# A decoder block on one core: the first projection section in another order, and the causal mask added by VectorE

## The chip, the core and the metric

The kernel runs on one core of one Trainium2 chip. The metric is the device time of one execution in microseconds (us); lower is better. The core's engines work side by side and meet at semaphores only: TensorE (PE; its weight loads are the rows PEld), VectorE (DVE), ScalarE (ACT), GpSimd (POOL) and SyncE (SP), whose queue issues the transfers from HBM.

## The reference

One hybrid decoder block over 256 tokens of 1024 features, all in float32:

```python
xn = rmsnorm(x, norm_mix)
z = xn @ w_in                      # 1024 x 8192: B_A, C_A, X_A, Q, K, V, G_A, G_B
branch_a = (bg * causal_dwconv(cg * xa, conv_a_w)) @ w_out_a
qh = rmsnorm(heads(q), q_norm)     # 8 heads of 128
kh = rmsnorm(heads(k), k_norm)
branch_b = attention(qh, kh, heads(v)) @ w_out_b   # one block of 256 keys: plain causal softmax
x = x + (sigmoid(ga) * branch_a + sigmoid(gb) * branch_b) @ w_o
u = causal_dwconv(rmsnorm(x, norm_ffn) @ w_up, ffn_conv_w) + ffn_conv_b
x = x + (silu(u[..., :D_FF]) * u[..., D_FF:]) @ w_down     # D_FF = 2816
```

With 256 tokens the block-sparse attention has one block, so every query sees the keys up to its own position, and the mask is the causal one.

## The kernel before

**Products in three passes.** Float32 operands are split in two fp32r numbers, a high part (a rounded copy that ScalarE makes) and a low part (the difference, which VectorE makes). TensorE then does high times high, high times low and low times high. Weights come as a stream of 1 MB units, 128 partitions of 2048 numbers, into `raw` with four slots (L75). ScalarE writes `w_hi` from `raw` (L304, or L317 for a quarter of a unit), VectorE writes `w_lo` (L536, L544), TensorE multiplies (L852 to L854 where tokens are the output's rows, L871 and L873 where features are), and the slot is loaded again (L239).

**The first section, Q.** Four units: the projection's 1024 output columns in two halves c = 0, 1, and the 1024 input features in eight tiles k, four to a unit, so units 0 and 1 hold half 0 and units 2 and 3 half 1. One k tile of one half is a quarter of a unit: 128 x 512 numbers, 256 KB. The first twelve quarters are loaded, split and used one by one, unit 3 as a whole (L234, `split_hi(3, ...)`, `split_lo(3, 4)`). The transposed input `xT` comes in five parts (L219 to L221): k tile 0 with the norm's weights (132 KB), k tile 1 (128 KB), then pairs of k tiles (256 KB each). All these transfers are issued by SP in the order of L223 to L234. Each x tile is scaled by the norm's weights and split as well (L326 on ScalarE, L563 on VectorE). TensorE takes half 0 with all eight k tiles first, then half 1, and per k tile and token tile t the three passes; each k tile of a half is six matmuls of 128x512 that wait, ahead of the first, for the low parts of both operands. That makes 96 such matmuls. The section's sums stay in four banks, `zb`.

**The row scale.** The norm's 1/rms is applied to the results, so its sum of squares isn't needed first: ScalarE squares all of xT (L334), VectorE sums over k (L575, one reduction that reads 128x2048), TensorE sums over the partitions (`total_x`, L902, after unit 2), VectorE and GpSimd turn that into `rx` (L578, L282), VectorE writes `diag` (L552), TensorE broadcasts it (L885, after the last product of the section). ScalarE then scales the banks into `qkv` (L353) and squares them (L359); the next section (K, of the same form) may write a bank again only when its squares are taken (`qk_squared`), and needs the low part of its own units.

**Ahead of it** TensorE multiplies ones by ones nine times (L892, `keep_busy(WARM_UPS)`); each of these fp32 products shows as two matmuls.

**Attention.** Eight heads, one for each of the units 12 to 19 of the gates' projections. In such a step TensorE does `turn_qk`, half of the unit (`feature_tile`), the head's scores (L953 to L956), turns the probabilities of the head before (L963), does the other half and weighs the values (L971, L972). The scores of one head lie in one bank: 256 columns for queries 128 to 255, 128 for queries 0 to 127. The mask is a product as well: an identity times a bf16 mask (L954, L956) is accumulated onto the two diagonal blocks. VectorE takes the row maxima from the bank (L647, L648), scales them (L650), and ScalarE takes the exponentials from the bank with the row sums (L394, L396). VectorE normalises them (L655 to L658). The order of work on every engine is written out by hand; each engine does its list in order.

## Time and profile before

| | |
|---|---|
| runs (3) | 463.4, 463.7 and 464.33 us, median 463.7 us |
| the profiled execution | 463.67 us, its span 461.7 us |
| TensorE (PE) busy | 455.5 us, 99% of the span |
| VectorE (DVE) busy | 357.8 us, 77% |
| ScalarE (ACT) busy | 258.0 us, 56% |
| moved from and to HBM | 84.76 MB, mean 184 GB/s |
| the chain that ended last | PE 82%, DVE 11%, ACT 3%, DMA 2% |

The profile is of one execution; its times are us from the start of the span. The span leaves out 1.97 us of the execution's own time. A row of the timeline has its start, its duration, the engine and the line, what is written from what, the shapes, how many instructions were merged, and in brackets how long the engine was idle just before and what released it. A matmul's duration holds its way through the array, so matmuls overlap: in a run of them the distance between two starts, and not the duration, is what one costs.

### The profile page before, as it was taken

To read this page: it belongs to the slowest core of one execution; us is meant where nothing else is said; L and a number is where in the kernel's file an instruction comes from. 1 tells how busy PE (TensorE), PEld (TensorE's weight loads), DVE (VectorE), ACT (ScalarE), POOL (GpSimd) and SP (SyncE) were. 2 spreads that over 40 slices of the span, in tenths; PEclk is the share of its full clock that TensorE was granted. 3 is DMA by queue.
4 is the path that set the end of the run, shared out by engine and by line. 5 is a ranking of instruction groups with operands and counts; after the bars stand their busy time and mean duration, and the time that the engine had idled before them with its cause. 6 is when DMAs were issued, how large, how long until landed. Compare 5 with 4: busy or idle time off the path is not lost.

```text
span 461.7 us, 6685 instructions
## 1 busy us (share of the span) xinstructions
PE 455.5 (99%) x2430; PEld 391.8 (85%) x2430; DVE 357.8 (77%) x465; ACT 258.0 (56%) x318; POOL 11.9 (3%) x21
## 2 busy tenths in 40 slices
PE   8999999999999999999999999999999999999997
PEld 7788888888888888888888788888888888888885
DVE  4869674878776579868788578989989888988874
ACT  5767654554553746346445337658665655656631
POOL 1000040000000000000000020000000000000000
PEclk9999999999999999999999999999999999999999
DMA  7965955343435445544776254246565555556102
GB/s 248 395 243 219 358 186 182 99 175 104 170 98 190 165 187 183 182 166 160 283 285 241 94 182 181 93 136 239 228 217 182 182 182 187 188 180 219 44 0 91
DMA packets 14561, 84.76 MB, mean 184 GB/s; under 512 B 1616, under 2 KB 2000, under 8 KB 5072
## 3 DMA queue, kind: packets, MB, share of 16 engines
q1 hardware_dynamic: 14544, 84.53, 50.9%
q8 instruction: 11, 0.18, 0.2%
q14 instruction: 6, 0.05, 0.0%
HBM read 83.47 MB, written 1.05 MB: 183 GB/s over the span
## 4 chain that ended last, share of the span: by engine, by line
PE 82%; DVE 11%; ACT 3%; DMA 2%; SPq 1%; issue 1%; ACTq 0%
PE bank L871 33%; PE bank L873 17%; PE bank L852 9%; PE bank L853 9%; PE bank L854 9%; DVE w_lo L536 4%; ACT w_hi L304 2%; DMA raw<-stream 2%; DVE qkv L625 1%; DVE qkv L690 1%; DVE gates L575 1%; SPq L217 1%; PE bank L944 1%; PE bank L971 1%; PE bank L953 1%
## 5 line engine op out<-in xcount | busy, mean ns | idle before, releaser
L871 PE MATMUL bank<-acts,w_hi 128*128 128x512 f32 (+1 forms) x800 | 202.5, 394 | 0.2 <-DVE qkv L625 0.2
L536 DVE TENSOR_TENSOR w_lo<-raw,w_hi 128x2048 fp32r<-128x2048 f32 x74 | 169.1, 2289 | 35.2 <-ACT w_hi L304 34.9
L871 PEld LDWEIGHTS bank<-acts,w_hi 128*128 128x128 f32 x800 | 144.1, 189 | 26.8 <-DVE qkv L625 0.4
L304 ACT ACTIVATE w_hi<-raw 128x2048 fp32r<-128x2048 f32 x74 | 141.2, 1913 | 24.6 <-PE bank L854 14.4
L873 PEld LDWEIGHTS bank<-acts,w_lo 128*128 128x128 f32 x800 | 109.4, 190 | 8.1
L873 PE MATMUL bank<-acts,w_lo 128*128 128x256 f32 (+1 forms) x800 | 111.8, 282 | 0.0
L852 PE MATMUL bank<-w_hi,acts 128*128 128x512 f32 x216 | 85.8, 397 | 1.6 <-DVE w_lo L544 1.5
L853 PE MATMUL bank<-w_lo,acts 128*128 128x512 f32 x216 | 84.9, 393 | 0.0
L854 PE MATMUL bank<-w_hi,acts 128*128 128x512 f32 x216 | 84.8, 393 | 0.0
L852 PEld LDWEIGHTS bank<-w_hi,acts 128*128 128x128 f32 x216 | 41.1, 190 | 10.9 <-DVE w_lo L544 2.2
L854 PEld LDWEIGHTS bank<-w_hi,acts 128*128 128x128 f32 x216 | 41.0, 190 | 8.9
L853 PEld LDWEIGHTS bank<-w_lo,acts 128*128 128x128 f32 x216 | 41.1, 190 | 7.9
L790 DVE SCALAR_TENSOR_TENSOR gates<-qkv,prm,gates 128x255 f32<-128x255 f32 (+1 forms) x88 | 36.8, 478 | 1.7 <-ACT gates L475 1.7
L384 ACT ACTIVATE qkv<-bank 128x512 f32<-128x512 f32 x20 | 11.9, 593 | 42.3 <-PE bank L873 42.3
L475 ACT ACTIVATE gates<-qkv,prm 128x256 f32<-128x256 f32 x44 | 24.0, 594 | 9.5 <-DVE qkv L779 9.3
L625 DVE TENSOR_TENSOR qkv<-bank,qkv 128x512 f32<-128x512 f32 x20 | 13.8, 688 | 11.5 <-ACT qkv L384 11.5
L466 ACT ACTIVATE qkv<-bank 128x512 f32<-128x512 f32 x22 | 13.1, 595 | 16.7 <-PE bank L873 16.5
L487 ACT ACTIVATE acts<-gates 128x512 fp32r<-128x512 f32 x10 | 6.3, 632 | 22.5 <-DVE gates L796 22.5
L777 DVE TENSOR_TENSOR qkv<-bank,qkv 128x512 f32<-128x512 f32 x22 | 15.1, 687 | 2.8 <-ACT qkv L466 2.8
L779 DVE TENSOR_TENSOR qkv<-qkv,r_row 128x512 f32<-128x512 f32 x22 | 15.2, 692 | 0.8
L370 ACT ACTIVATE qkT<-bank,prm 128x256 f32<-128x256 f32 x8 | 3.8, 474 | 18.2 <-PE bank L944 18.2
L481 ACT ACTIVATE gates<-gates 128x256 f32<-128x256 f32 x22 | 8.9, 405 | 5.5 <-DVE gates L790 5.4
(102 smaller groups left out, 260.7 us busy)
## 6 DMA issues: line engine op xcount, KB each, us to landing
raw<-stream SPq DMA_DIRECT2D x74, 1024.0 KB, 4.8
raw<-stream SPq DMA_DIRECT2D x12, 256.0 KB, 6.5
x_tok<-x SPq DMA_DIRECT2D x4, 256.0 KB, 6.0
out<-qkv SPq DMA_DIRECT2D x4, 256.0 KB, 2.1
qkv<-xT SPq DMA_DIRECT2D x3, 256.0 KB, 6.2
qkv<-norm_ffn SPq DMA_DIRECT2D x1, 512.0 KB, 6.9
qkv<-xT SPq DMA_DIRECT2D x1, 132.0 KB, 2.5
qkv<-xT SPq DMA_DIRECT2D x1, 128.0 KB, 3.3
```

The costliest lines, as they stand in the source:

```text
L304: act.activation(w_hi[:, slot, :], raw[:, slot, :], ACT.Copy).then_inc(hi_ready, 1)
L475: act.activation(y_up[:, u, g, :], up_sc[:, u, g, :], ACT.Identity, scale=prm[:, bass.ds(col * 3 + (PC_FW + 2), 1)], bias=prm[:, bass.ds(c ...
L536: dve.tensor_tensor(w_lo[:, slot, :], raw[:, slot, :], w_hi[:, slot, :].bitcast(F32), ALU.subtract).then_inc(lo_ready, 1)
L625: dve.tensor_tensor(into, high_part(feature_banks(n)), into, ALU.add).then_inc(unit_taken, 1)
L777: dve.tensor_tensor(up_sc[:, u, :, :], high_part(up_pairs[u]), up_sc[:, u, :, :], ALU.add).then_inc(up_taken, 1)
L779: dve.tensor_tensor(up_sc[:, u, :, :], up_sc[:, u, :, :], r_row[:].rearrange("p (a t) -> p a t", a=1).to_broadcast([P, 2, SEQ]), ALU.mult) ...
L790: dve.scalar_tensor_tensor(out=y, in0=up_sc[:, u, g, 0:SEQ - shift], scalar=w, in1=y, op0=ALU.mult, op1=ALU.add).then_inc(signal, 1)
L852: pe.matmul(out_, st(0), mv(0), start=start, stop=False)
L853: pe.matmul(out_, st(0), mv(1), start=False, stop=False)
L854: return pe.matmul(out_, st(1), mv(0), start=False, stop=stop)
L871: pe.matmul(pair[:, a, :], weight_tile(0, k), operand(k, slice(0, 2 * SEQ)), start=k == 0, stop=False)
L873: last = pe.matmul(pair[:, a, SEQ:2 * SEQ], weight_tile(1, k), operand(k, slice(0, SEQ)), start=False, stop=k == KT - 1)
```

## The change

- The twelve quarters become sixteen, in the order of `FIRST`: both halves of k tiles 0, 1 and 2, then k tiles 3 to 7 of half 0, then k tiles 3 to 7 of half 1. Loads, splits and products follow it.
- The loads: the first xT part is issued from ScalarE's queue, the others by SP behind the quarters of `FIRST`.
- TensorE waits for the high parts before a quarter's first two matmuls, for the low part of x before the next two, and for the low part of the weights before the last two; the token tile is now the inner loop.
- The squares are summed over k by three additions of halves (VectorE, in place) in place of the reduction.
- Where ScalarE waits for `rx` in the first section: behind the split of the next section's unit 0, and no longer ahead of it.
- 11 warm-up products in place of 9.
- The causal mask is a float32 tile `mask` (128 zeros, 128 with the diagonal block). VectorE adds it to the scores while it takes the row maximum and writes the masked scores to `probs`; ScalarE's exponentials read them there. TensorE's two mask products per head are gone, and its scores of a head wait for the maxima of the head before, no longer for its exponentials.

```diff
-WARM_UPS = 9
+WARM_UPS = 11
-QUARTERS = 12
+FIRST = [(k, c) for k in range(3) for c in range(2)] + [(k, c) for c in range(2) for k in range(3, 8)]
+CLOSES = {(3, 0): (1, 1), (7, 0): (2, 1), (3, 1): (3, 1), (7, 1): (4, 1)}
...
-            load_xT(0)
-            load_quarter(0)
-            load_xT(1)
-            load_quarter(1)
-            for i in range(2, len(XT_PARTS)):
-                load_xT(i)
-                load_quarter(2 * i - 2)
-                load_quarter(2 * i - 1)
-            for q in range(KT, QUARTERS):
-                load_quarter(q)
+            for k, c in FIRST:
+                load_quarter(k, c)
+                if k < 3 and c == 1:
+                    load_xT(k + 1)
+                if (k, c) == (3, 0):
+                    load_xT(4)
             sp.dma_start(prm[:], params).then_inc(prm_landed, 16)
-            sp.dma_start(raw[:, 3, :], stream[3, :, :]).then_inc(raw_landed[3], 16)
...
+            act.dma_start(xT_cols[:, 0:XT_PARTS[0][1]], xT[:, 0:XT_PARTS[0][1]]).then_inc(xT_landed[0], 16)
...
+            for k, c in FIRST[0:12]:
+                if c == 0:
+                    xT_hi_part(k)
+                if (k, c) == (7, 0):
+                    act.activation(xT_sq, xT_feat, ACT.Square).then_inc(x_squared, 1)
+                quarter_hi_part(k, c)
+            for k, c in FIRST[12:]:
+                quarter_hi_part(k, c)
...
+            for k, c in FIRST[0:12]:
+                if c == 0:
+                    xT_lo_part(k)
+                quarter_lo_part(k, c)
+            dve.wait_ge(x_squared, 1)
+            for n, tiles in enumerate((4, 2, 1)):
+                into = xT_sq[:, 0:tiles, :]
+                dve.tensor_tensor(into, into, xT_sq[:, tiles:2 * tiles, :], ALU.add).then_inc(x_summed if tiles == 1 else x_folded, 1)
+                if tiles > 1:
+                    dve.wait_ge(x_folded, n + 1)
+            for k, c in FIRST[12:]:
+                quarter_lo_part(k, c)
...
+            def first_section():
+
+                for k, c in FIRST:
+                    wait_quarter(pe, hi_ready, quarter_hi, k, c)
+                    if c == 0:
+                        pe.wait_ge(xT_hi, k + 1)
+                    for a, w in ((0, 0), (1, 0), (0, 1)):
+                        if a and c == 0:
+                            pe.wait_ge(xT_ready, k + 1)
+                        if w:
+                            wait_quarter(pe, lo_ready, quarter_lo, k, c)
+                        for t in range(TT):
+                            last = pe.matmul(zb[2 * c + t][:], x_tile(a, k, t), quarter((w_hi, w_lo)[w], k, c),
+                                             start=k == 0 and a == w, stop=k == KT - 1 and w == 1)
+                    if (k, c) in CLOSES:
+                        last.then_inc(weights_used, CLOSES[k, c][1])
+                    if (k, c) == (4, 1):
+                        total_x()
+                pe.wait_ge(ident_ready, 1)
+                broadcast("x", 1)
...
-                dve.reduce_max(mx[:, par, 0:1], score_ps[:, 0:SEQ], AX_X)
-                dve.reduce_max(mx[:, par, 1:2], score_ps[:, SEQ:SEQ + P], AX_X).then_inc(max_found, 1)
+                if u == 0:
+                    dve.wait_ge(mask_ready, 1)
+                if u >= 2:
+                    dve.wait_ge(probs_turned, u - 1)
+                dve.tensor_tensor_reduce(probs[:, par, 0:2, :], score_ps[:, 0:SEQ].rearrange("p (a k) -> p a k", a=2), mask[:],
+                                         1.0, MASKED, ALU.add, ALU.max, mx[:, par, 0:1])
+                dve.tensor_tensor_reduce(probs[:, par, 2, :], score_ps[:, SEQ:SEQ + P], mask[:, 1, :],
+                                         1.0, MASKED, ALU.add, ALU.max, mx[:, par, 1:2]).then_inc(max_found, 1)
...
-                    pe.wait_ge(exp_done, h)
+                    pe.wait_ge(max_found, h)
                 q, k = qkT[:, h % 2, 0, :], qkT[:, h % 2, 1, :]
-                pe.matmul(score_ps[:, 0:SEQ], q[:, P:SEQ], k, start=True, stop=False)
-                pe.matmul(score_ps[:, P:SEQ], ident_bf[:], mask_bf[:], start=False, stop=True)
-                pe.matmul(score_ps[:, SEQ:SEQ + P], q[:, 0:P], k[:, 0:P], start=True, stop=False)
-                pe.matmul(score_ps[:, SEQ:SEQ + P], ident_bf[:], mask_bf[:], start=False, stop=True).then_inc(scores_ready, 1)
+                pe.matmul(score_ps[:, 0:SEQ], q[:, P:SEQ], k, start=True, stop=True)
+                pe.matmul(score_ps[:, SEQ:SEQ + P], q[:, 0:P], k[:, 0:P], start=True, stop=True).then_inc(scores_ready, 1)
```

**TensorE at the start of the program.** The warm-ups and the first products, before; `quarter_lo` and `xT_ready` are the low parts, and `xT_hi` and `quarter_hi` below the high ones:

```order
L892 MATMUL bank<-ones 128x128 [waits ones_ready]
L892 MATMUL bank<-ones 128x128 x8
L852 MATMUL bank<-w_hi,acts 128x512 [waits xT_ready,quarter_lo]
L853 MATMUL bank<-w_lo,acts 128x512
L854 MATMUL bank<-w_hi,acts 128x512
```

The same place in the changed kernel, up to the second quarter:

```order
L903 MATMUL bank<-ones 128x128 [waits ones_ready]
L903 MATMUL bank<-ones 128x128 x10
L932 MATMUL bank<-w_hi,acts 128x512 [waits xT_hi,quarter_hi]
L932 MATMUL bank<-w_hi,acts 128x512
L932 MATMUL bank<-w_hi,acts 128x512 [waits xT_ready]
L932 MATMUL bank<-w_hi,acts 128x512
L932 MATMUL bank<-w_lo,acts 128x512 [waits quarter_lo]
L932 MATMUL bank<-w_lo,acts 128x512
L932 MATMUL bank<-w_hi,acts 128x512 [waits quarter_hi]
L932 MATMUL bank<-w_hi,acts 128x512 x3
```

The wait for the low parts has moved behind four of the six matmuls, and two warm-ups are added.

**VectorE in a head of the attention,** from the maxima of one head to its reciprocal, before:

```order
L647 TENSOR_REDUCE mx<-bank 128x1 [waits scores_ready]
L648 TENSOR_REDUCE mx<-bank 128x1
L650 TENSOR_SCALAR negmx<-mx 128x2 [waits max_found]
L632 COPY probsT<-bank 128x384 [waits probs_turned]
L536 TENSOR_TENSOR w_lo<-raw,w_hi 128x2048 [waits hi_ready]
L655 RECIPROCAL rsums<-psums 128x2 [waits exp_done]
```

And in the changed kernel; the rows ISA are the additions with their maximum, each followed by one that writes `mx`:

```order
L656 ISA probs,mx<-bank,mask 128x256 [waits probs_turned,scores_ready]
L656 ISA mx 128x1
L658 ISA probs,mx<-bank,mask 128x128
L658 ISA mx 128x1
L661 TENSOR_SCALAR negmx<-mx 128x2 [waits max_found]
L637 COPY probsT<-bank 128x384 [waits probs_turned]
L541 TENSOR_TENSOR w_lo<-raw,w_hi 128x2048 [waits hi_ready]
L666 RECIPROCAL rsums<-psums 128x2 [waits exp_done]
```

Two instructions have become four ahead of the scaled maximum, and everything behind them is in the same order.

## Rows read from the trace of the kernel before

**Rows 1.** The page's first part: busy time of the engines and share of the span.

```profile
PE 455.5 (99%) x2430; PEld 391.8 (85%) x2430; DVE 357.8 (77%) x465; ACT 258.0 (56%) x318; POOL 11.9 (3%) x21
```

**Rows 2.** Timeline of PE, 0 to 32 us: start, duration, line, shapes.

```profile
0.98 4.21 PE L892 MATMUL bank<-ones 128*128 128x128 f32 x18 [0.98 <-POOL ones L268]
6.00 0.80 PE L852 MATMUL bank<-w_hi,acts 128*128 128x512 f32 x1 [0.80 <-DVE w_lo L544]
...
9.99 0.40 PE L852 MATMUL bank<-w_hi,acts 128*128 128x512 f32 x1
...
21.36 0.39 PE L854 MATMUL bank<-w_hi,acts 128*128 128x512 f32 x1
22.44 0.50 PE L852 MATMUL bank<-w_hi,acts 128*128 128x512 f32 x1 [0.69 <-DVE w_lo L544]
...
31.27 0.60 PE L885 MATMUL bank<-diag,ones 128*128 128x128 f32 x4
31.63 0.48 PE L852 MATMUL bank<-w_hi,acts 128*128 128x512 f32 x1
```

**Rows 3.** Timeline of ACT, 4 to 32 us.

```profile
4.58 0.63 ACT L317 ACTIVATE w_hi<-raw 128x512 fp32r<-128x512 f32 x1 [0.83 <-DMA raw<-stream]
...
6.71 0.63 ACT L317 ACTIVATE w_hi<-raw 128x512 fp32r<-128x512 f32 x1 [1.10 <-DMA raw<-stream]
8.27 0.91 ACT L326 ACTIVATE acts<-qkv 128x256 fp32r<-128x256 f32 x2 [0.93 <-DMA qkv<-xT]
9.08 1.14 ACT L317 ACTIVATE w_hi<-raw 128x512 fp32r<-128x512 f32 x2
10.24 0.91 ACT L326 ACTIVATE acts<-qkv 128x256 fp32r<-128x256 f32 x2
...
14.85 1.90 ACT L334 ACTIVATE gates<-qkv 128x2048 f32<-128x2048 f32 x1
...
29.88 1.27 ACT L359 ACTIVATE gates<-bank,rx 128x512 f32<-128x512 f32 x2
```

**Rows 4.** Timeline of DVE, 5 to 32 us.

```profile
5.25 0.69 DVE L544 TENSOR_TENSOR w_lo<-raw,w_hi 128x512 fp32r<-128x512 f32 x1 [0.97 <-ACT w_hi L317]
...
17.90 3.88 DVE L575 TENSOR_REDUCE gates<-gates 128x256 f32<-128x2048 f32 x1
...
25.86 0.16 DVE L578 TENSOR_SCALAR sst<-bank 128x2 f32<-128x2 f32 x1 [0.67 <-PE bank L902]
27.00 0.49 DVE L552 TENSOR_SCALAR diag<-ident,rx 128x128 f32<-128x128 f32 x2 [0.98 <-POOL rx L282]
28.87 2.29 DVE L536 TENSOR_TENSOR w_lo<-raw,w_hi 128x2048 fp32r<-128x2048 f32 x1 [1.39 <-ACT w_hi L304]
```

**Rows 5.** Timeline, 88 to 102 us: PE in two heads of the attention.

```profile
89.39 0.60 PE L971 MATMUL bank<-probsT,qkv 128*128 128x256 f32 x2
...
90.05 0.60 PE L944 MATMUL bank<-ident,qkv 128*128 128x128 f32 x4
...
93.29 0.60 PE L953 MATMUL bank<-qkT 128*128 128x256 f32 x2
...
93.72 0.22 PE L954 MATMUL bank<-mask_bf,ident_bf 128*128 128x128 bf16 x1
...
93.78 0.44 PE L955 MATMUL bank<-qkT 128*128 128x128 f32 x2
...
94.11 0.50 PE L963 MATMUL bank<-ident,probs 128*128 128x128 f32 x3
```

**Rows 6.** Windows, one head: PE, PEld, DVE, ACT, POOL busy, PEclk, DMA, GB/s.

```profile
94.36:102.20 7.84, 7.84 (x52) 6.93 (x51) 6.18 (x14) 4.04 (x8) 0.00 (x0) 1.00 0.40 154
```

**Rows 7.** Groups, 78 to 150 us: busy, mean ns, idle before and its releaser.

```profile
L647 DVE TENSOR_REDUCE mx<-bank 128x1 f32<-128x256 f32 x8 | 3.4, 423 | 6.7 <-PE bank L956 6.7
...
L648 DVE TENSOR_REDUCE mx<-bank 128x1 f32<-128x128 f32 x8 | 2.2, 281 | 0.0
...
L396 ACT ACTIVATION_READ_ACCUMULATOR probs<-bank,negmx 128x1 f32 x8 | 1.6, 198 | 0.0
```

More of the change, by code:

```diff
@@ L86, in build @@
         ident = sb("ident", [P, P])
-        ident_bf = sb("ident_bf", [P, P], BF16)
-        mask_bf = sb("mask_bf", [P, P], BF16)
+        mask = sb("mask", [P, 2, P])
         ones = sb("ones", [P, P])
@@ L155, in build @@
         raw_landed = [sem(f"raw_landed{s}") for s in range(SLOTS)]
-        quarter_landed = [raw_landed[q // 4] if q % 4 == 3 else sem(f"quarter_landed{q}") for q in range(QUARTERS)]
+        quarter_landed = {(k, c): raw_landed[2 * c + k // 4] if k % 4 == 3 else sem(f"quarter_landed{k}_{c}") for k, c in FIRST}
         quarter_hi, quarter_lo = sem("quarter_hi"), sem("quarter_lo")
@@ L192, in build, with quarter, quarter_count, wait_quarter @@
         down_ready, out_ready = sem("down_ready"), sem("out_ready")
-        def quarter(q):
-            return slice(q % 4 * UNIT // 4, (q % 4 + 1) * UNIT // 4)
-        def quarter_count(q):
-            return q - q // 4 + 1
+        def quarter(part, k, c):
+            return part[:, 2 * c + k // 4, k % 4 * (UNIT // 4):(k % 4 + 1) * (UNIT // 4)]
+        def quarter_count(k, c):
+            at = FIRST.index((k, c))
+            return at + 1 - sum(FIRST.index(q) < at for q in CLOSES)
+        def wait_quarter(engine, closed, counted, k, c):
+            if (k, c) in CLOSES:
+                engine.wait_ge(closed, CLOSES[k, c][0])
+            else:
+                engine.wait_ge(counted, quarter_count(k, c))
         block = ctx.enter_context(nc.Block())
@@ L214, in load_x, with load_quarter @@
                     sp.dma_start(x_tok[:, t, cols], x[t * P:(t + 1) * P, cols]).then_inc(x_landed[t][c], 16)
-            def load_quarter(q):
-                sp.dma_start(raw[:, q // 4, quarter(q)], stream[q // 4, :, quarter(q)]).then_inc(quarter_landed[q], 16)
+            def load_quarter(k, c):
+                cols = slice(k % 4 * (UNIT // 4), (k % 4 + 1) * (UNIT // 4))
+                sp.dma_start(quarter(raw, k, c), stream[2 * c + k // 4, :, cols]).then_inc(quarter_landed[k, c], 16)
             def load_xT(i):
@@ L269, in _ @@
             pool.memset(ident[:], 0.0).then_inc(zeroed, 1)
-            pool.memset(ident_bf[:], 0.0).then_inc(zeroed, 1)
-            pool.memset(mask_bf[:], 0.0).then_inc(zeroed, 1)
+            pool.memset(mask[:], 0.0).then_inc(zeroed, 1)
             pool.memset(half[:], -0.5).then_inc(half_ready, 1)
-            pool.wait_ge(zeroed, 3)
-            for m in (ident, ident_bf):
-                pool.affine_select(out=m[:], in_=m[:], compare_op=ALU.not_equal, fill=1.0, base=0,
-                                   pattern=[[-1, P]], channel_multiplier=1).then_inc(ident_ready, 1)
-            pool.affine_select(out=mask_bf[:], in_=mask_bf[:], compare_op=ALU.is_ge, fill=MASKED, base=0,
+            pool.wait_ge(zeroed, 2)
+            pool.affine_select(out=ident[:], in_=ident[:], compare_op=ALU.not_equal, fill=1.0, base=0,
                                pattern=[[-1, P]], channel_multiplier=1).then_inc(ident_ready, 1)
+            pool.affine_select(out=mask[:, 1, :], in_=mask[:, 1, :], compare_op=ALU.is_ge, fill=MASKED, base=0,
+                               pattern=[[-1, P]], channel_multiplier=1).then_inc(mask_ready, 1)
             pool.wait_ge(half_ready, 1)
@@ L349, in qkv_section @@
                         act.wait_ge(weights_used, i * SLOTS + (s + 1))
+                        if squares and i == 0:
+                            act.wait_ge(x_rms, 1)
                         if not squares and c == 0:
@@ L895, in _, with x_tile @@
             keep_busy(WARM_UPS)
+            def x_tile(part, k, t):
+                return acts[:, 1, k, part, t * P:(t + 1) * P]
             def total_x():
@@ L925, in qkv_section @@
                         last.then_inc(weights_used, 1)
-                        if first and slot == 2:
-                            total_x()
-                        if first and slot == 3:
-                            pe.wait_ge(ident_ready, 3)
-                            broadcast("x", 1)
-            qkv_section(0, True)
+            first_section()
             with pe.Fori(1, SEC_V + 1) as i:
-                qkv_section(i, False)
+                qkv_section(i)
             pe.wait_ge(xn_split, 1)
```

92 lines of the change are left out of this document (31 added, 61 removed).

## The prediction

> **What bounds the kernel now.** I read the shares of the engines first. TensorE is busy for 455.5 of 461.7 us [rows 1], so whatever doesn't change TensorE's own timeline is worth nothing, and whatever shortens it counts in full until another engine becomes late. Next the timeline of TensorE at the start [rows 2]: the reader is to see three losses there. First, the warm-ups end at 5.19, the engine is idle for 0.80 us, and the first product starts at 6.00, released by VectorE's low part. Second, the first nine products take 6.00 to 9.99, 0.44 us each, while the 50 from 9.99 to 21.36 take 0.227 us each: 128x512 at 0.43 and at about 0.21 are the engine's two levels, 1.2 and 2.4 GHz. (The granted clock of the window view is 1.00 in a head of the attention [rows 6]; at the start I go by the distance of the starts.) The nine cost 3.99 - 9 x 0.227 = 1.95 us more than at full clock. Third, the stall at 21.6 to 22.44, again behind a low part: VectorE's reduction runs from 17.90 for 3.88 us, and a quarter's low part is queued behind it [rows 4]. The start adds up: 6.00 + 96 x 0.227 + 1.95 + 0.85 for the stall + 2 x 0.36 for the sum over partitions and the broadcast (the latter 31.27 to 31.63, the former taken as the same) = 31.3, against 31.63 seen; 0.3 us is lost in restarts. Last I read a head of the attention [rows 5, 6, 7].
>
> **The second section starts at 31.63 now. When will it start?** It needs TensorE to be through with the first section, the low part of its own unit 0, and the squares of the first half. I work out all three.
>
> *TensorE.* 18 warm-up matmuls take 4.21 us, or about 4.0 without the last one's way through the array; 22 take 4.9, so the warm-ups end at about 5.8 or 5.9. The first product now needs the high parts. Those of the first quarter were ready at 4.58 + 0.63 = 5.21 [rows 3], while the low part came 0.7 us later [rows 4]. The same 388 KB are ahead of it (132 of xT, 256 of the quarter), and they are issued no later. So the first product starts at 5.8, without an idle stretch, and the two additional warm-ups cost nothing, as they end about where the idle stretch ended.
>
> Do the quarters arrive in time, with both halves wanted together? Adding up the loads in order of issue: before, 772 KB had landed when ScalarE woke at 6.71, 1028 at 8.27, 1284 by 9.08, 1796 by 10.24 [rows 3]. In the new order these are the same sums: 772 KB is x tile 1, 1028 KB is quarter (1,0), 1284 is (1,1), 1796 is (2,0). So the high part of (1,0) is there at 8.27 + 0.63 = 8.9, that of (2,0) at about 11.0. TensorE has 12 products per k tile now, 2.7 us at full clock: with three slow ones it asks for (1,0) at 5.8 + 3 x 0.43 + 9 x 0.227 = 9.1 and for (2,0) at 11.9. Both are there, the first only just. From k tile 3 on TensorE needs 1.36 us per quarter, and ScalarE and VectorE make one, with an x tile, in 1.0 to 1.2 us.
>
> With n slow products TensorE is done at 5.8 + 96 x 0.227 + 0.72 + 0.2 n + 0.2 for restarts = 28.5 + 0.2 n.
>
> **The clock.** 4.2 us of warm-ups alone did not raise it, and after an idle stretch of 0.8 us it rose 3.99 us into the products [rows 2]. Without that stretch the engine works unbroken from 0.98 on. The rise can come between 5.8 (n = 0) and 9.99, as before (n = 9 or 10). I take it nearer to the early end, at about 7.1, n = 3, because 6 us of unbroken work is then already more than what sufficed after the gap: TensorE is done at 29.1. The bounds are 28.5 and 30.5.
>
> The Trainium skill, "TensorE: Matmul & The Clock Gate", Part 1, says that the moment of the rise depends on when the first matmul falls, and that one kernel showed 6, 11 or 14 slow matmuls from run to run. By that page n would be anything from 6 to 14, whether there is a gap or not, and the time would be up to about 2 us above my sum; this is the first rival below. The trace of before has one such start, with nine.
>
> *VectorE.* Ahead of the squaring ScalarE now has ten quarters and eight x tiles, one quarter more than before, where it began at 14.85 [rows 3]; with up to 0.9 us of waiting for arrivals it starts at 15.4 to 16.3 and ends by 18.2, and the high part of (7,0) is made by 18.8. TensorE asks for it at 29.1 - 0.7 - 6 x 1.36 = 20.2, so 1.4 us of cover is left. The three additions read 1024, 512 and 256 columns; by the subtraction of 2048 in 2.29 us and of 512 in 0.69 [rows 4] they take about 1.2 + 0.7 + 0.4 = 2.3 us in place of 3.88. They run from about 20.1 to 22.4, the low part of (4,1) is ready at 23.1, and TensorE, which now asks for it behind four products, wants it at about 23.8. So the third loss goes too; if the additions were late by a microsecond, 0.3 us of it would come back. The remaining low parts end at 25.0. `sst` (25.86 before) then starts at 25.1, the diagonals end 1.63 us later as before (25.86 to 27.49 [rows 4]), at 26.7, and the low part of the next section's unit 0 takes 2.29: 29.0. Before, this low part started at 28.87 because ScalarE made the high part only after it had waited for `rx`; that wait is now behind it.
>
> *ScalarE.* `rx` at 26.1, two copies and two squarings of banks at 1.2 us a pair [rows 3]: 28.5.
>
> The three are 29.1, 29.0 and 28.5: the section starts at 29.1, **2.5 us earlier than 31.63**. Even with n = 0 VectorE holds it at 29.0. That bounds the gain of this part: 1.1 (n = 10) to 2.7. Behind it every section is TensorE's own: the waits on VectorE and ScalarE there have several microseconds, as their engines are busy for 77% and 56% [rows 1].
>
> **The attention.** Now 93.29 to 94.11, from the scores to the turning of the probabilities: 0.82 us [rows 5]. Without the masks it is two matmuls of 256 columns and two of 128; the same shapes without a mask, L971 and L972, take 89.39 to 90.05, 0.66. The difference is 0.16 us, eight times 1.3 us. The lower bound is the distance behind a mask product alone, 93.72 to 93.78, twice: 0.12, or 1.0 us in all; the upper one 0.2, or 1.6 us, if the switch between bf16 and fp32 costs more than the one pair shows. TensorE is never idle in a head (7.84 of 7.84 [rows 6]), so all of it counts.
>
> VectorE pays for it. The maxima cost 0.42 and 0.28 us [rows 7]. The additions with a maximum have no row. From below: as long as the reductions, and 0.16 for each instruction that writes `mx`, the shortest of VectorE [rows 4], so 1.0 us. From above: twice the reductions and 0.2 for each such instruction (ScalarE's takes 0.198 [rows 7]), so 1.8 us. I take 1.1, near the reductions, because a subtraction with a bank as one source is also paced by its columns. That adds 0.4 us to 6.18 in a head of 7.68: 1.1 us stays free (0.4 at the upper bound). The maxima, the exponentials and the normalised probabilities come 0.4 us later, and TensorE turns these only in the next head, over 3 us later. `probs` is now written earlier, but the transposition that it waits for is a head old. ScalarE's exponentials read `probs` instead of a bank; at 0.47 us this is hidden either way.
>
> **Sum.** 463.67 - 2.5 - 1.3 = 459.87 us against the profiled execution, which lies within 0.03 us of the median. I forecast **459.8 us** (span about 457.9).
>
> **Rivals.**
>
> 1. *The clock doesn't follow the gap*: n = 9 or 10, so the section starts at 30.5 and the gain is 1.1 + 1.3 = 2.4: 461.3 us; with n = 7, 460.8. For it speaks that 4.2 us of warm-ups did nothing. Chance 0.22.
> 2. *The transfers starve the first k tiles*: ScalarE's queue and SP's share the same DMA engines, the two halves need 256 KB more per k tile at once, and each of (0,1), (1,0) and (2,0) comes 0.5 us late; the gaps keep the clock low to the end of k tile 1 as well: 461.5 us. Against it: the sums of bytes above. Chance 0.08.
> 3. *The masks were free*: TensorE's saving in a head is eaten by a new wait of the same size, on `max_found` or on the probabilities: 461.1 us. Against it are the 3 us of distance. Chance 0.06.
> 4. *Slower: VectorE becomes the bound of the attention.* It is free for 7.84 - 6.18 = 1.66 us in a head now. If the two additions with their writes take over 0.70 + 1.5 = 2.2 us, TensorE waits for low parts; to lose the 3.8 us and 0.93 more it takes (3.8 + 0.93) / 8 = 0.6 us beyond that, so 2.8 us, four times the reductions: 464.6 us or more. The Trainium skill, "Vector Engine (DVE) Microarchitecture Reference", section 7, says of this family of instructions that two SBUF sources that aren't bf16 halve its rate; here one source is in PSUM, and even so the page's factor would stop at half of what this rival needs. Chance 0.03.
>
> No change within 0.93 us (0.2%, about what a measurement of this kernel can tell from none) has 0.04: rivals 1 and 3 together would be 462.4 and nearly that. The forecast has the remaining 0.57.
>
> **Numbers.** The range is 458.9 to 461.4: below, both parts at their upper bounds (2.7 + 1.6) and half a microsecond of scatter between executions; above, rival 1. Faster by over 0.2%: 0.93; within: 0.04; slower: 0.03.
>
> **What would show it.** The first product at 5.8 behind no idle time; the number of products at 0.43 us (three; rival 1: nine); no stall of TensorE between 20 and 25; the second section's first product at 29.1; heads of 7.68 us in place of 7.84; VectorE at about 6.6 in a head. I am wrong if the quarters (1,0) and (2,0) show idle time ahead of them, if the second section waits for VectorE beyond 29.5, or if a head is not shorter.

## The result

The changed kernel takes 459.47 us in the median of four runs (459.34 to 459.52), the kernel before 463.88 (463.40 to 464.33): a ratio of 0.9893 with a 95% interval of 0.987 to 0.9916, 4.4 us faster by the medians. (The quotient of the medians is 0.9905, inside the interval.) The forecast was 459.8. The profiled execution's span went from 461.7 to 457.6 us, 4.1 us.

### The profile page after: what moved, and what is told of

It is laid out like the page before. It is cut to its first block, busy times and chain, and to the rows that moved or that the text cites. A ratio compares the mean times of both kernels' runs of the same rounds, so it can differ in the third digit from the quotient of the medians.

```text
span 457.6 us, 6688 instructions
## 1 busy us (share of the span) xinstructions
PE 452.9 (99%) x2418; PEld 390.3 (85%) x2418; DVE 356.7 (78%) x486; ACT 259.0 (57%) x321; POOL 11.6 (3%) x19
## 4 chain that ended last, share of the span: by engine, by line
PE 86%; DVE 10%; ACT 2%; issue 1%; POOL 0%; ACTq 0%; POOLq 0%
PE bank L882 33%; PE bank L884 17%; PE bank L863 9%; PE bank L864 9%; PE bank L865 9%; PE bank L932 5%; DVE w_lo L541 4%; ACT w_hi L308 2%; DVE qkv L630 1%; DVE qkv L701 1%; PE bank L903 1%; PE bank L973 1%; PE bank L964 1%; PE bank L989 1%; DVE qkv L718 1%
## 5 line engine op out<-in xcount | busy, mean ns | idle before, releaser
L541 DVE TENSOR_TENSOR w_lo<-raw,w_hi 128x2048 fp32r<-128x2048 f32 x73 | 166.8, 2289 | 33.6 <-ACT w_hi L308 33.3
L308 ACT ACTIVATE w_hi<-raw 128x2048 fp32r<-128x2048 f32 x73 | 139.2, 1913 | 18.2 <-PE bank L865 14.4
L863 PE MATMUL bank<-w_hi,acts 128*128 128x512 f32 x184 | 72.2, 393 | 0.1
L864 PE MATMUL bank<-w_lo,acts 128*128 128x512 f32 x184 | 71.8, 390 | 0.0
L865 PE MATMUL bank<-w_hi,acts 128*128 128x512 f32 x184 | 71.7, 389 | 0.0
L863 PEld LDWEIGHTS bank<-w_hi,acts 128*128 128x128 f32 x184 | 34.6, 188 | 7.3 <-DVE acts L744 0.6
L865 PEld LDWEIGHTS bank<-w_hi,acts 128*128 128x128 f32 x184 | 34.5, 188 | 7.3
L864 PEld LDWEIGHTS bank<-w_lo,acts 128*128 128x128 f32 x184 | 34.6, 188 | 6.7
L932 PE MATMUL bank<-w_hi,acts 128*128 128x512 f32 x64 | 17.7, 398 | 0.0
L932 PEld LDWEIGHTS bank<-w_hi,acts 128*128 128x128 f32 x64 | 11.7, 188 | 2.9 <-ACT w_hi L321 0.6
```

The lines of the kernel that those rows point to most:

```text
L308: act.activation(w_hi[:, slot, :], raw[:, slot, :], ACT.Copy).then_inc(hi_ready, 1)
L541: dve.tensor_tensor(w_lo[:, slot, :], raw[:, slot, :], w_hi[:, slot, :].bitcast(F32), ALU.subtract).then_inc(lo_ready, 1)
L863: pe.matmul(out_, st(0), mv(0), start=start, stop=False)
L864: pe.matmul(out_, st(0), mv(1), start=False, stop=False)
L865: return pe.matmul(out_, st(1), mv(0), start=False, stop=stop)
L932: last = pe.matmul(zb[2 * c + t][:], x_tile(a, k, t), quarter((w_hi, w_lo)[w], k, c), start=k == 0 and a == w, stop=k == KT - 1 and w == 1)
```

## The profile after

The page's first part for the changed kernel; TensorE is the bound as before [rows 1], with 2.6 us less work:

```profile
PE 452.9 (99%) x2418; PEld 390.3 (85%) x2418; DVE 356.7 (78%) x486; ACT 259.0 (57%) x321; POOL 11.6 (3%) x19
```

The timeline of PE at the start, which answers to [rows 2]:

```profile
0.98 4.68 PE L903 MATMUL bank<-ones 128*128 128x128 f32 x22 [0.98 <-POOL ones L274]
5.45 1.20 PE L932 MATMUL bank<-w_hi,acts 128*128 128x512 f32 x4
6.49 0.62 PE L932 MATMUL bank<-w_lo,acts 128*128 128x512 f32 x2
...
22.26 1.07 PE L932 MATMUL bank<-w_hi,acts 128*128 128x512 f32 x4
23.25 0.73 PE L932 MATMUL bank<-w_lo,acts 128*128 128x512 f32 x2
23.82 0.50 PE L916 MATMUL bank<-ones,gates 128*128 128x2 f32 x4
...
28.41 0.60 PE L896 MATMUL bank<-diag,ones 128*128 128x128 f32 x4
28.80 0.50 PE L863 MATMUL bank<-w_hi,acts 128*128 128x512 f32 x1
```

All three losses are gone. There is no idle time between the warm-ups and the first product, at 5.45 in place of 6.00. The first four products take 6.49 - 5.45 = 1.04 us, 0.26 each: not one is slow. The stall behind the reduction (0.85 us) has shrunk to the 0.1 us by which the low part of (4,1) was late at 23.25. The second section starts at 28.80 in place of 31.63, 2.83 us earlier.

DVE and ACT in the same stretch answer to [rows 4] and [rows 3]:

```profile
20.19 2.40 DVE L577 TENSOR_TENSOR gates<-gates 128x1024 f32<-128x1024 f32 x3
22.52 2.49 DVE L546 TENSOR_TENSOR w_lo<-raw,w_hi 128x512 fp32r<-128x512 f32 x4
24.92 0.16 DVE L583 TENSOR_SCALAR sst<-bank 128x2 f32<-128x2 f32 x1
26.06 0.48 DVE L556 TENSOR_SCALAR diag<-ident,rx 128x128 f32<-128x128 f32 x2 [0.98 <-POOL rx L286]
26.46 2.29 DVE L541 TENSOR_TENSOR w_lo<-raw,w_hi 128x2048 fp32r<-128x2048 f32 x1
```

```profile
21.91 1.92 ACT L308 ACTIVATE w_hi<-raw 128x2048 fp32r<-128x2048 f32 x1 [0.35 <-DMA raw<-stream]
26.04 1.27 ACT L361 ACTIVATE qkv<-bank,rx 128x512 f32<-128x512 f32 x2 [2.21 <-POOL rx L286]
27.20 1.27 ACT L367 ACTIVATE gates<-bank,rx 128x512 f32<-128x512 f32 x2
```

The low part of the next unit is ready at 28.75, the squares at 28.47, and TensorE is through at 28.41 + 0.39: the three ends meet within 0.33 us.

A head of the attention, which answers to [rows 5] and [rows 6]; first PE and DVE in the timeline, then two heads as windows:

```profile
90.21 0.60 PE L973 MATMUL bank<-qkT 128*128 128x256 f32 x2
90.65 0.38 PE L974 MATMUL bank<-qkT 128*128 128x128 f32 x2
90.87 0.49 PE L981 MATMUL bank<-ident,probs 128*128 128x128 f32 x3
91.07 0.42 DVE L656 CUSTOM_DVE_ANT_0 probs<-bank,mask 128x256 f32<-128x256 f32 x1 [0.67 <-PE bank L974]
...
91.42 0.08 DVE L656 DVE_READ_ACCUMULATOR2_ANT mx<- 128x1 f32 x1
```

```profile
97.89:105.57 7.68, 7.68 (x49) 6.88 (x48) 6.22 (x16) 4.12 (x9) 0.00 (x0) 1.00 0.42 138
105.57:113.25 7.68, 7.68 (x49) 6.88 (x48) 6.22 (x16) 4.12 (x9) 0.00 (x0) 1.00 0.40 141
```

From the scores to the turning it is 0.66 us in place of 0.82, and a head takes 7.68 us in place of 7.84. VectorE's share in a head rose from 6.18 to 6.22 us only.

## The experiments

Each kernel differs from the changed one (C), or from the one before (B), by the edit shown. The ratio is to the kernel before on the same chip; C itself stands at 0.9893 and, in its repetition, at 0.9891. 0.001 is 0.46 us. "Over C" compares medians, with the repetition's 459.23 us. That repetition ran on the chip of the kernels with the reduction, with all waits ahead and with the old order, where B took 463.91 us. The kernels with the wait for `rx`, with SP's queue and with more additions ran on a chip where B took 463.68, so their distances from C carry an uncertainty of 0.2 us more.

### The mask alone, and the first section alone

B with the mask part of the diff, which is this and the tile `mask` with what reads `probs`:

```diff
 # B
-                dve.reduce_max(mx[:, par, 0:1], score_ps[:, 0:SEQ], AX_X)
+                dve.tensor_tensor_reduce(probs[:, par, 0:2, :], score_ps[:, 0:SEQ].rearrange("p (a k) -> p a k", a=2), mask[:],
+                                         1.0, MASKED, ALU.add, ALU.max, mx[:, par, 0:1])
...
-                pe.matmul(score_ps[:, P:SEQ], ident_bf[:], mask_bf[:], start=False, stop=True)
```

Then C with the same lines turned back.

> The kernel before with the mask change alone (first section and 9 warm-ups as before). The two parts are independent: TensorE is never idle in a head, so each head is 0.16 to 0.18 us shorter and the kernel 1.3 to 1.5 us faster than before, about 462.5 us. The rival, that part of the 4.4 us measured in the attention is only won because the start is earlier, gives less than 1 us.

> The changed kernel with the mask as before (two mask products per head, maxima from the bank). The second section starts at 28.8 us as in the changed kernel, so 2.8 us under before, about 461.0 us; the heads are 7.85 us again. With e1 the two gains add up to 4.1 to 4.4 us if the parts are independent; if they overlap, the sum of the two is over 4.8 us.

| kernel | median (us) | ratio, 95% | span | second section starts |
|---|---|---|---|---|
| B with the mask change | 462.38 | 0.9962 (0.9949 to 0.9975) | 460.3 | 31.53 |
| C without it | 460.49 | 0.9927 (0.9910 to 0.9944) | 458.5 | 28.43 |

The spans of the profiled executions are 1.4 and 3.2 us under B's 461.7, and 0.9962 x 0.9927 = 0.9889, the ratio of both together within its interval. (Of the 3.2 us, 0.37 come from this execution's section start at 28.43, not 28.80.) By the medians, with B at 464.08 on this chip, the two are worth 1.7 and 3.6 us. That is 5.3 together, more than the 4.8 from which I had wanted to conclude that they overlap; with intervals of plus or minus 0.6 and 0.8 us the medians can't decide it. The traces can. From the first head's scores to the eighth's it takes 54.02 us in B (78.53 to 132.55) and 54.03 in C without the mask change; 52.90 in B with it and 52.92 in C. And the mask change alone leaves the second section's start at 31.53. Each part does its work in its own place, whether the other is there or not.

### The clock and the warm-ups

```diff
 # B
-WARM_UPS = 9
+WARM_UPS = 11
```

> The kernel before with 11 warm-ups alone. Theory: the clock rises during unbroken work, at about 5.4 us as in the changed kernel; the first product still starts at 6.0 (its low part is the bound), so the nine slow products go (1.95 us less), but at full clock the first quarters arrive too slowly for half 0 alone and the reduction still stalls it: 0.5 to 1.5 us faster than before. Rival (the clock doesn't follow the warm-ups): nine slow products again and no change.

Measured: 464.09 us, a ratio of 1.0008 (0.9993 to 1.0024): no change. My 0.5 to 1.5 us were wrong; the rival had the time right, but not its reason. PE in this kernel:

```profile
0.98 4.26 PE L892 MATMUL bank<-ones 128*128 128x128 f32 x22 [0.98 <-POOL ones L268]
5.83 0.50 PE L852 MATMUL bank<-w_hi,acts 128*128 128x512 f32 x1 [0.58 <-DVE w_lo L544]
...
7.70 0.50 PE L852 MATMUL bank<-w_hi,acts 128*128 128x512 f32 x1 [0.21 <-DVE w_lo L544]
9.79 0.50 PE L852 MATMUL bank<-w_hi,acts 128*128 128x512 f32 x1 [0.46 <-DVE w_lo L544]
22.95 0.50 PE L852 MATMUL bank<-w_hi,acts 128*128 128x512 f32 x1 [1.98 <-DVE w_lo L544]
...
31.80 0.60 PE L885 MATMUL bank<-diag,ones 128*128 128x128 f32 x4
```

The clock was up before the warm-ups ended (22 of them take hardly longer than 18 did), and no product is slow. But everything that this gives is waited away: ahead of k tiles 1 and 2, and 1.98 us behind the reduction. The broadcast starts at 31.80, even later than the 31.27 of B. So in this execution B could not use an early clock, and the median says the same: its 1.95 us of slow products cost nothing. The two longest of the twelve executions, 465.97 and 466.50 us, have a mean granted clock of 0.996 where the others have 0.999 or 1.000. They were not profiled; what brought their clock down is not shown.

```diff
 # C
-WARM_UPS = 11
+WARM_UPS = 9
```

> The changed kernel with 9 warm-ups. They end at 5.0 to 5.2 us and the first product starts at 5.45, so the idle stretch is 0.3 to 0.5 us. Theory that an idle stretch ahead of the products keeps the clock low: about nine slow products, TensorE done with the first section 1.5 to 1.8 us later, the kernel 1.3 to 1.7 us slower than the changed one (about 461.0). Rival (the clock rises when it rises, whatever the warm-ups): within 0.3 us of the changed kernel.

Measured: median 459.20, a ratio of 0.9897 (0.9880 to 0.9914), the same as C. So the 1.3 to 1.7 us of my theory don't show in the median. The six executions were 458.86, 459.04, 459.14, 459.27, 459.81 and 460.90 us, and the profiled one is the slowest:

```profile
0.98 4.21 PE L903 MATMUL bank<-ones 128*128 128x128 f32 x18 [0.98 <-POOL ones L274]
5.69 2.08 PE L932 MATMUL bank<-w_hi,acts 128*128 128x512 f32 x4 [0.50 <-ACT w_hi L321]
7.56 1.05 PE L932 MATMUL bank<-w_lo,acts 128*128 128x512 f32 x2
8.41 1.68 PE L932 MATMUL bank<-w_hi,acts 128*128 128x512 f32 x4
9.94 0.62 PE L932 MATMUL bank<-w_lo,acts 128*128 128x512 f32 x2
```

Ten products take 4.25 us: some nine are slow, and the second section starts at 30.31. That execution is 1.7 us over the median, the price that my theory had named, but it is not what 9 warm-ups do every time. In the profiles of C itself none (first) and three to four (repetition, 5.70 to 7.31 for four) were slow. So the number differs between executions of one kernel. The Trainium skill says the same in "TensorE: Matmul & The Clock Gate", Part 1. The traces agree; here it was 0, 3 to 4, and 9 or 10.

> The changed kernel itself again, as the base of the runs beside it: about 4.4 us under the kernel before, about 459.5 us. The 9 warm-ups of the run before this one gave 459.2 us in the median with one execution of six at 460.9, so the scatter of this one is of interest: theory (11 warm-ups keep TensorE busy until the first product, so the clock is up by then in every execution) expects all executions within 0.5 us; rival (the warm-ups decide nothing) expects one in five or so at 1.5 us more.

Measured: 459.23 us (458.98 to 459.58), 0.9891 (0.9873 to 0.9910), all within 0.6 us. In nine executions of C none was as slow as the one of six with 9 warm-ups.

The profiles of all kernels of this document, read side by side, say more. The levels are read from the distances of the starts: the windows' granted clock is 1.00 in B from 6 to 10 us, where the products stand 0.43 us apart, so it doesn't show the low level there. Here are the warm-ups and the first products of C's repetition, then of the kernel with ScalarE's wait ahead (below):

```profile
0.98 5.06 PE L903 MATMUL bank<-ones 128*128 128x128 f32 x22 [0.98 <-POOL ones L274]
5.70 1.77 PE L932 MATMUL bank<-w_hi,acts 128*128 128x512 f32 x4
```

```profile
0.98 4.06 PE L902 MATMUL bank<-ones 128*128 128x128 f32 x22 [0.98 <-POOL ones L274]
5.34 1.20 PE L931 MATMUL bank<-w_hi,acts 128*128 128x512 f32 x4 [0.30 <-ACT w_hi L321]
```

- In seven of the eleven profiles with 22 warm-up matmuls these take less than 5.06 us (4.06 to 4.97): the clock rose while they ran. No product is slow in any of the seven, though three of them show an idle stretch ahead of the first product (0.30, 0.44 and 0.58 us). A gap behind a clock that has risen did no harm.
- In the other four they take 5.06 us, all at the lower level, and the products follow within about 0.1 us. None (one profile) or three to four (three profiles) are slow.
- In the three profiles with 18 warm-ups (B, B with the mask change, and the one above) these take 4.21 us, all at the lower level, and 0.80, 0.73 and 0.50 us of idle time follow. Nine or ten products are slow.

So where the clock was still low at the end of the warm-ups, it came back by 7.4 us without the gap and at about 10 us behind it, in four profiles against three. That speaks for a benefit of closing the gap in such executions. It isn't proven, and by their times the five faster executions with 9 warm-ups did without it.

### What holds the start of the second section

The reduction in place of the three additions:

```diff
 # C
-        x_sums = xT_sq[:, 0, :]
+        x_sums = gflat[:, 1024:1024 + SEQ]
...
-            for n, tiles in enumerate((4, 2, 1)):
-                into = xT_sq[:, 0:tiles, :]
-                dve.tensor_tensor(into, into, xT_sq[:, tiles:2 * tiles, :], ALU.add).then_inc(x_summed if tiles == 1 else x_folded, 1)
-                if tiles > 1:
-                    dve.wait_ge(x_folded, n + 1)
+            dve.tensor_reduce(x_sums, xT_sq.rearrange("p k t -> p t k"), axis=AX_X, op=ALU.add).then_inc(x_summed, 1)
```

> The changed kernel with the one reduction over the squares (3.88 us) in place of the three additions (2.40 us). Theory (VectorE's list holds both TensorE's quarter (4,1) and the second section's start): the low part of (4,1) comes 1.5 us later, TensorE stalls there for 1.0 to 1.3 us, and the second section starts at 30.1 to 30.3 us in place of 28.80: 1.3 to 1.5 us slower than the changed kernel. Rival (the reduction was covered): no difference.

Measured: 461.01 us (460.21 to 462.62), 0.9932 (0.9910 to 0.9953), 1.8 us over C's repetition. PE in the profiled execution, one of the longer ones:

```profile
22.18 1.07 PE L928 MATMUL bank<-w_hi,acts 128*128 128x512 f32 x4
24.89 0.72 PE L928 MATMUL bank<-w_lo,acts 128*128 128x512 f32 x2 [1.64 <-DVE w_lo L546]
25.45 0.50 PE L912 MATMUL bank<-ones,gates 128*128 128x2 f32 x4
25.81 1.74 PE L928 MATMUL bank<-w_hi,acts 128*128 128x512 f32 x4
27.35 1.05 PE L928 MATMUL bank<-w_lo,acts 128*128 128x512 f32 x2
28.20 1.74 PE L928 MATMUL bank<-w_hi,acts 128*128 128x512 f32 x4
29.78 0.62 PE L928 MATMUL bank<-w_lo,acts 128*128 128x512 f32 x2
```

The stall of 1.64 us was expected (a little longer than I said). What follows was not: the ten products from 25.81 to 29.78 take 3.97 us in place of 2.3. The clock fell to its lower level after the stall and came back 4 us later: the granted clock is 0.60 from 26 to 27 us, 0.50 to 29 and 0.69 to 30. In such an execution the stall costs 1.7 us again, and the second section starts at 31.96. Two of the six executions, 462.50 and 462.62 us, have a mean granted clock of 0.995, the others (460.21 to 461.29) 0.999 or 1.000. These others are 1.0 to 2.1 us over C, around the 1.3 to 1.5 us that I expected of the stall alone.

ScalarE's wait for `rx` back ahead of the split:

```diff
 # C
-                        if squares and i == 0:
-                            act.wait_ge(x_rms, 1)
...
+            act.wait_ge(x_rms, 1)
             qkv_section(0, True)
```

> The changed kernel with ScalarE's wait for rx back ahead of the split of the next section's unit 0. rx comes at 26.0 us, the high part then takes until 27.9, VectorE's low part until 30.2, and the copies and squarings until 30.3: theory (this wait holds the second section) expects it to start at 30.3 in place of 28.8, the kernel 1.3 to 1.5 us slower than the changed one. Rival (hidden, TensorE's own end counts alone): no difference.

Measured: 460.99 us (460.23 to 461.46), 0.9935 (0.9923 to 0.9947), 1.8 us over C. DVE and PE:

```profile
28.33 2.29 DVE L540 TENSOR_TENSOR w_lo<-raw,w_hi 128x2048 fp32r<-128x2048 f32 x1 [1.39 <-ACT w_hi L308]
```

```profile
28.80 0.60 PE L895 MATMUL bank<-diag,ones 128*128 128x128 f32 x4
30.75 0.49 PE L862 MATMUL bank<-w_hi,acts 128*128 128x512 f32 x1 [1.34 <-DVE w_lo L540]
```

TensorE is through the first section 0.4 us later than in C (its broadcast starts at 28.80, not 28.41), and then waits 1.34 us for the low part that ScalarE's moved wait has made late. The second section starts at 30.75, 1.95 us after C's; I had expected 30.3 and 1.3 to 1.5 us. The place of this one wait holds more than half of the first section's gain of 2.8 us.

All waits of a quarter ahead of its products:

```diff
 # C, for every quarter
-                    wait_quarter(pe, hi_ready, quarter_hi, k, c)
-                    if c == 0:
-                        pe.wait_ge(xT_hi, k + 1)
+                    if c == 0:
+                        pe.wait_ge(xT_ready, k + 1)
+                    wait_quarter(pe, lo_ready, quarter_lo, k, c)
                     for a, w in ((0, 0), (1, 0), (0, 1)):
-                        if a and c == 0:
-                            pe.wait_ge(xT_ready, k + 1)
-                        if w:
-                            wait_quarter(pe, lo_ready, quarter_lo, k, c)
```

> The changed kernel with all waits of a quarter ahead of its first product (the high products don't lead). The first product then waits for the low part at 6.1 to 6.2 us in place of 5.45, so TensorE is 0.7 us later through the section; VectorE, which holds the second section at 28.75, is not. 0.5 to 0.8 us slower than the changed kernel, and more in executions in which the idle stretch ahead of the products keeps the clock low. Rival (only VectorE's end counts): no difference.

Measured: 460.39 us, 0.9917 (0.9900 to 0.9933), 1.2 us over C. The first product starts at 6.16, the second section at 29.82, 1.0 us after C's 28.80. It is more than I expected because there are three places and not one: the first product (0.7 us), (1,0) with 0.24 us of idle time, and (4,1), which starts at 23.38 behind the additions.

The sixteen quarters in the old order:

```diff
 # C
-FIRST = [(k, c) for k in range(3) for c in range(2)] + [(k, c) for c in range(2) for k in range(3, 8)]
+FIRST = [(k, c) for c in range(2) for k in range(8)]
...
-                if k < 3 and c == 1:
-                    load_xT(k + 1)
-                if (k, c) == (3, 0):
-                    load_xT(4)
+                if c == 0 and k in (0, 1, 3, 5):
+                    load_xT({0: 1, 1: 2, 3: 3, 5: 4}[k])
```

> The changed kernel with its sixteen quarters in the old order, all of half 0 before half 1, and xT's parts between them as before. Theory (half 0 alone asks for a k tile every 1.36 us, faster than 384 KB of it arrive in the first 10 us, so a clock that is up early is lost to waits): stalls ahead of the k tiles 1, 2 and 3 of 0.3 to 0.8 us each, 0.8 to 1.5 us slower than the changed kernel. Rival (the order is worth nothing, the gain is the clock's, the additions' and the leading high products'): within 0.3 us.

Measured: 459.78 us (459.37 to 460.32), 0.9905 (0.9888 to 0.9921), 0.55 us over C; below my range, and through another place. PE and ACT:

```profile
15.45 0.61 PE L930 MATMUL bank<-w_lo,acts 128*128 128x512 f32 x2
16.40 1.20 PE L930 MATMUL bank<-w_hi,acts 128*128 128x512 f32 x4 [0.34 <-ACT w_hi L319]
```

```profile
13.93 1.90 ACT L338 ACTIVATE gates<-qkv 128x2048 f32<-128x2048 f32 x1
15.74 3.74 ACT L319 ACTIVATE w_hi<-raw 128x512 fp32r<-128x512 f32 x7
```

The early k tiles show no idle time: once the high products lead, the loads keep up (three to four products were slow in this execution, which helps). The one stall is at k tile 7, whose high part is queued behind ScalarE's squaring of 1.90 us. With three k tiles of both halves done first, TensorE comes to (7,0) at 19.54 and the squaring is covered. The intervals of this kernel and of C overlap; it is the stall in the trace that shows the cause. The second section starts at 29.66 here and at 29.05 in the profile of C's repetition, which has as many slow products: 0.6 us, the size of this stall.

The first part of xT from SP's queue:

```diff
 # C
-            act.dma_start(xT_cols[:, 0:XT_PARTS[0][1]], xT[:, 0:XT_PARTS[0][1]]).then_inc(xT_landed[0], 16)
...
+            load_xT(0)
             for k, c in FIRST:
```

> The changed kernel with all of xT issued by SP, the first part ahead of the first quarter, as before. Theory (the issue costs SP 0.39 to 0.45 us, while the 388 KB ahead of the first product are the same): x tile 0 lands earlier (3.2 us in place of 4.4), the first quarter at 4.5 to 4.8 as now, the later ones up to 0.4 us later; the first product within 0.3 us, the kernel within 0.3 us of the changed one. Rival (two queues are faster together): all quarters 0.4 us or more later and 0.4 us slower.

Measured: 459.52 us (459.08 to 459.69), 0.9909 (0.9894 to 0.9923), within 0.3 us of C by the medians. x tile 0 is split from 3.15 on (4.37 in C), the first quarter from 4.91 (4.78 in C). The first product starts at 5.59 (5.45 in C). The second queue moves the order of arrival and gains nothing that shows.

### How much VectorE can bear in a head

```diff
 # C; range(3), and range(7) in the second kernel
                 dve.wait_ge(scores_ready, u + 1)
+                for e in range(3):
+                    spare = x_tok[:, e // 4, e % 4 * SEQ:(e % 4 + 1) * SEQ]
+                    dve.tensor_tensor(spare.rearrange("p (a k) -> p a k", a=2), diag[:], diag[:], ALU.add)
```

> The changed kernel with three additions of 128x256 more on VectorE in each head (0.42 us each, 1.2 us in all, into a tile that isn't used yet), ahead of the maxima. VectorE is busy for 6.22 of 7.68 us in a head, so 1.46 us are free: theory expects heads of 7.68 us and no change (within 0.3 us). Rival (the free time can't be used, because VectorE's waits for the scores and for ScalarE stay where they are, or the later maxima stop TensorE): 1 us or more slower.

> The same with seven additions (2.8 to 2.9 us per head). Theory (VectorE becomes the bound where its free time of 1.46 us is used up): heads of about 9.0 to 9.1 us, 8 x 1.4 = 11 us slower than the changed kernel, less what the units of work ahead absorb at the first heads: 7 to 11 us slower. Rival: no bound from VectorE before 3 us, no change.

Measured: 460.86 us with three, 0.9935 (0.9922 to 0.9948), 1.6 us over C, and 469.08 with seven, 1.0112 (1.0098 to 1.0127), 9.9 us over it. With three, the heads from the third on take 7.68 us, as the theory said, but the second head's scores wait. ACT and PE in that kernel at this place, then the same place in C:

```profile
82.00 0.51 ACT L399 ACTIVATE probs<-probs,negmx 128x256 f32<-128x256 f32 x1 [4.79 <-DVE negmx L664]
...
83.25 0.46 ACT L379 ACTIVATE qkT<-bank,prm 128x256 f32<-128x256 f32 x1
...
83.76 0.70 PE L976 MATMUL bank<-qkT 128*128 128x256 f32 x2 [0.89 <-ACT qkT L379]
```

```profile
80.68 0.51 ACT L399 ACTIVATE probs<-probs,negmx 128x256 f32<-128x256 f32 x1 [3.79 <-DVE negmx L661]
...
81.93 0.46 ACT L379 ACTIVATE qkT<-bank,prm 128x256 f32<-128x256 f32 x1
...
82.44 0.70 PE L973 MATMUL bank<-qkT 128*128 128x256 f32 x2
```

In the first head the maxima are late (VectorE comes from a low part), the exponentials follow them, and ScalarE takes the next head's queries and keys behind these. In C they are ready at 82.39 and TensorE wants them at 82.4: nothing is free there. The chain lies 1.32 us later than in C: 0.31 us because this execution's second section starts at 29.11, and 1.0 us for the three additions. 0.89 us of that is idle time of TensorE; from there to the next head's scores it loses 0.33 us more (8.10 against 7.77 us), behind the probabilities. The rest of the 1.6 us is the later second section.

With seven, VectorE is busy for 9.89 of 10 us in the attention, and a head takes 8.57 us: 6.22 plus seven additions at 0.33 us each in a row. I had priced them at 0.42 and expected heads of 9.0 to 9.1 us. That the total of 9.9 us lies in my range all the same has another reason, the start of the attention: TensorE is idle for 2.23 us ahead of the second head's scores, the clock falls behind that (granted 0.80 from 86 to 87 us, then 0.50 to 90), and the first two distances from scores to scores are 9.09 and 9.44 us against 6.75 and 7.77 in C. Those are 4.0 us; six heads at 0.89 us more are 5.3.

## Why the prediction came out

- **What bounds the kernel, and the sum.** Right: TensorE's own timeline, two places, 2.5 + 1.3 us forecast, 2.83 + 1.3 found (4.1 in the span; eight times 0.17 less 0.1 at the second head). The forecast is 0.3 us high because of the first term. Two of its numbers don't follow from its own sums and change nothing: rival 1 with n = 7 comes to 460.6 us, not 460.8, and VectorE's 29.0 bounds the first term at 2.6 us, not 2.7.
- **The first product.** Forecast 5.8, found 5.45. I let all 22 warm-ups run at the lower level; the clock rose among the last of them.
- **The clock: the step that missed.** I took one value, three slow products, and bounded it by 0 and 10. The profiles show 0, 3 to 4 and 9 or 10. My premise that 4.2 us of warm-ups don't raise the clock came from one execution: in seven of the eleven profiles with 22 warm-up matmuls it rose before they ended. A fixed number was the wrong form of this step. That the time hardly shows the miss is due to the next point. Nor did I ask what an early clock would give the kernel before: nothing (11 warm-ups there: 1.0008). So my wording, that the nine slow products cost 1.95 us, holds for TensorE's row and not for the time.
- **Arrivals.** Right for the three slow products that I assumed: adding up the kilobytes in order of issue gave no starvation. With none slow, TensorE is a little ahead of the high parts, and the first three quarters take 4.54 us (5.45 to 9.99) in place of 3 x 1.36 = 4.08. So an early clock is worth less than I reckoned in the changed kernel as well: the second section starts at 28.80 with no slow product and at 29.05 with three to four, which is the 29.1 of the forecast.
- **VectorE, ScalarE.** Forecast 29.0 and 28.5 for the start of the second section, found 28.75 and 28.47; the three additions 2.3 us, found 2.40. That the moved wait for `rx` and the additions are each needed is shown by the two kernels without them (1.8 us each, of the additions' in part through the clock). They don't add up: whichever is undone holds the same start.
- **The order of the quarters.** I had argued that it does no harm. What it is worth, 0.55 us, and that it covers the squaring, I had only half seen: the cover of 1.4 us for (7,0) in the prediction is this effect. In C it is 0.6 us (the high part is ready at 18.95, its products start at 19.54).
- **The masks.** Forecast 0.16 us per head, found 0.16 to 0.17. Comparing L953 to L956 with a pair of the same shapes gave it. The 0.1 us lost at the second head is a change that I had called hidden: ScalarE's exponentials take 0.510 and 0.387 us from `probs` in place of 0.475 and 0.360 from the bank. In B the second head's queries and keys are ready 0.30 us before TensorE wants them (85.13 against 85.43); in C nothing is left.
- **VectorE's price.** Mis-sized: forecast 0.4 us more per head, found 0.04. The additions take 0.423 and 0.286 us, as the reductions did, and the instruction that writes `mx` 0.08 us, overlapped by the next. The Trainium skill ("Vector Engine (DVE) Microarchitecture Reference", section 7) speaks of half the rate with two SBUF sources that aren't bf16. No run here tests that, as one source of this instruction is in PSUM.
- **Rival 1** happens in single executions: at 460.9 us in the one of six with 9 warm-ups. **Rivals 2 and 3** didn't happen. **Rival 4** didn't happen either, and its threshold was wrong: I took the mean free time of a head, 1.66 us, for the slack. In the steady heads of the changed kernel it is the free time that counts (1.46 us; with seven additions VectorE fills the head, and TensorE waits 0.62 us in each for its copy of the turned probabilities, not for a low part), but at the first head the slack is zero. As an estimate from the three additions, whose 1.0 us cost 1.3: had the new instruction cost 1 us more, the kernel would have lost about that at the start of the attention, and still been faster than before.

## What to carry to other kernels

The busy share says what an engine can bear in the mean; what it can bear at the first head of a pipeline has to be read from the one chain there, and may be nothing. Where a faster engine would only wait, find the three or four ends that meet at the next section's start and move all of them: here undoing any one of three edits gave back 1.2 to 1.8 of 2.8 us. And price a clock that rises by chance as a spread of the time, and ask of both kernels what they would do with it.

## What the runs showed of the hardware

- TensorE's clock rose between about 4 and 10 us from the start, differently in executions of the same kernel, with 18 or 22 warm-up matmuls ahead. The 4 is an estimate: 22 warm-ups that end at 5.04 and take 1.0 us less than the 5.06 of the lower level were at twice the clock for about their last 1.0 us.
- It fell again in two of the profiled kernels: behind 1.64 us of idle time inside dense work, for about 4 us (the reduction), and behind 2.23 us, for over 3 us (seven additions; all four executions of that kernel have a mean granted clock of 0.996). Idle times of 1.34 us (ScalarE's wait ahead) and 1.98 us (B with 11 warm-ups) didn't bring it down in the profiled executions.
- VectorE's addition with a maximum, from PSUM and SBUF to SBUF with the maximum aside, costs what the plain maximum from PSUM costs: 0.423 against 0.423 us for 128x256, 0.286 against 0.281 for 128x128. ScalarE's exponential of 128x256 takes 0.475 us from PSUM and 0.510 from SBUF.
